# Even and odd attention heads on separate halves of TensorE's rows, scores alternating between two banks

**Trace summary.** How to read it: one execution, slowest core, us unless ns; L and a number is a source line. 1 busy time by engine, 2 the same in 40 slices (tenths; PEclk the granted TensorE clock), 3 DMA queues, 4 the chain that set the end, 5 groups by cost and what they waited for, 6 DMA issues and landing times.

```text
span 1939.3 us, 28131 instructions
## 1 busy us (share of the span) xinstructions
PE 1838.0 (95%) x11226; PEld 1016.8 (52%) x11227; DVE 628.5 (32%) x1509; ACT 376.8 (19%) x612; POOL 0.3 (0%) x5
## 2 busy tenths in 40 slices
PE   7999999999999999999579999999999999999994
PEld 6555888754444444443165568886544444444431
DVE  3944212153322222222348442121543222222223
ACT  2024411021111111111120344110211111111110
POOL 0000000000000000000000000000000000000000
PEclk9999999999999999999889999999999999999997
DMA  8433243545999999999274332535469999999991
GB/s 276 154 130 126 92 174 130 217 170 231 390 406 402 403 398 409 406 399 404 83 238 151 125 129 87 189 115 217 186 256 405 400 409 393 401 410 396 405 396 67
DMA packets 118606, 522.41 MB, mean 269 GB/s; under 512 B 9220, under 2 KB 27652, under 8 KB 68424
## 3 DMA queue, kind: packets, MB, share of 16 engines
q1 hardware_dynamic: 118472, 520.54, 68.8%
HBM read 519.47 MB, written 1.05 MB: 268 GB/s over the span
## 4 chain that ended last, share of the span: by engine, by line
PE 90%; DMA 4%; DVE 3%; issue 1%; SPq 1%; ACT 1%; PEldq 1%; PEld 0%; POOLq 0%; DVEq 0%; ACTq 0%
PE ps L1002 22%; PE ps L592 18%; PE ps L600 15%; PE ps L1011 12%; PE ps L982 6%; PE ps L1043 6%; DMA arena<-in_w_in_dram 2%; DMA arena<-in_moe_w_dram 2%; PE ps L723 1%; PE ps L965 1%; PE ps L969 1%; PE ps L746 1%; PE ps L932 1%; PE ps L893 1%; PE ps L1028 1%
## 5 line engine op out<-in xcount | busy, mean ns | idle before, releaser
L1002 PE MATMUL ps<-arena,wide 128*32 128x512 f32 x4096 | 454.0, 595 | 0.0
L1002 PEld LDWEIGHTS ps<-arena,wide 128*32 128x32 f32 x4096 | 134.6, 110 | 306.2 <-issue 306.1
L592 PE MATMUL ps<-wide,arena 128*128 128x256 f32 x1152 | 264.5, 391 | 11.6 <-DMA arena<-in_w_in_dram 11.6
L592 PEld LDWEIGHTS ps<-wide,arena 128*128 128x128 f32 x1152 | 224.3, 196 | 46.3 <-issue 11.0
L1011 PE MATMUL ps<-arena,PT 128*32 128x512 f32 x2048 | 246.2, 598 | 2.0 <-DMA arena<-in_moe_w_dram 2.0
L1783 DVE SCALAR_TENSOR_TENSOR y_slots<-ps,slot_gate,y_slots 128x512 fp32r<-128x512 f32 x128 | 96.0, 750 | 282.3 <-ACT y_slots L1316 282.3
L1043 PE MATMUL ps<-y_slots,pickT 128*128 128x512 f32 x512 | 152.2, 419 | 15.6 <-DVE y_slots L1783 15.6
L1316 ACT ACTIVATE y_slots<-ps,slot_gate 128x512 fp32r<-128x512 f32 x128 | 88.1, 688 | 359.1 <-PE ps L1011 359.1
L600 PE MATMUL ps<-arena,wide 128*128 128x512 f32 (+1 forms) x384 | 156.0, 562 | 0.0
L1773 DVE TENSOR_TENSOR PT<-ps,PT 128x256 f32<-128x256 f32 x64 | 27.2, 425 | 353.6 <-ACT PT L1311 353.6
L1043 PEld LDWEIGHTS ps<-y_slots,pickT 128*128 128x128 f32 x512 | 87.0, 190 | 83.8 <-issue 52.0
(11 more groups left out here) (261 smaller groups left out, 1329.6 us busy)
## 6 DMA issues: line engine op xcount, KB each, us to landing
arena<-in_moe_w_dram SPq DMA_DIRECT2D x384, 1024.0 KB, 11.0
arena<-in_w_in_dram SPq DMA_DIRECT2D x16, 2048.0 KB, 8.1
third<-in_w_in_dram SPq DMA_DIRECT2D x12, 2048.0 KB, 9.0
arena<-in_w_in_dram SPq DMA_DIRECT2D x8, 1024.0 KB, 9.4
arena<-in_ret_w_o_dram SPq DMA_DIRECT2D x4, 2048.0 KB, 10.4
arena<-in_shared_w_dram SPq DMA_DIRECT2D x6, 1024.0 KB, 9.7
arena<-in_conv_w_pw_dram SPq DMA_DIRECT2D x2, 2048.0 KB, 7.8
third<-in_nsa_w_k_dram SPq DMA_DIRECT2D x2, 2048.0 KB, 8.6
```

Of the source, the lines that this page charges most:

```text
L592: last = pe.matmul(out[:, i * T:(i + 1) * T], w[:, k, c * P:(c + 1) * P], act[:, k, :], start=(k == 0), stop=(k == kc - 1))
L1002: last = pe.matmul(ps[i * SEAT:(i + 1) * SEAT, 6, :], xg[:, p // BATCH % 2, k, s:s + SEAT], w13[:, k, :, :], start=(k == 0), stop=(k == KD ...
```

**Starting point.**

- median of 3 runs: 1942.2 us (1938.63 to 1943.65)
- profiled execution: time, span: 1941.58 us, 1939.3 us
- granted TensorE clock, mean: 0.978
- PE busy: 1838.0 us, 95%
- PE weight loads (PEld) busy: 1016.8 us, 52%
- DVE, ACT busy: 628.5 us (32%), 376.8 us (19%)
- chain that ended last: PE 90%, DMA 4%, DVE 3%
- of it by line: L1002 22%, L592 18%, L600 15%, L1011 12%, ... L723 1%, L746 1%

**Computes.**

```python
def nsa(q, kc, vc, ks, vs, kw, vw, gl, pos, ...):      # B=1, T=256, G=2, HPG=4, DH=64
    q = (rope(q.reshape(B, T, NSA_HEADS, DH), pos, inv) * (DH ** -0.5)).reshape(B, T, G, HPG, DH)
    ...
    k_cmp = rope(compress(kc, pe_k, w1_k, w2_k), pos[:, end], inv)       # 15 keys per group
    s = jnp.einsum("btghd,bngd->bghtn", q, k_cmp).astype(jnp.float32)
    p = jnp.where(cmp_ok, jax.nn.softmax(jnp.where(cmp_ok, s, NEG), axis=-1), 0.0)
    o_cmp = jnp.einsum("bghtn,bngd->btghd", p.astype(v_cmp.dtype), v_cmp)
    ...                      # selected (ks, vs) and window (kw, vw): scores, mask, softmax, values
        sc = jnp.einsum("bqghd,bsgd->bghqs", qb, kb).astype(jnp.float32)
        pr = jax.nn.softmax(jnp.where(ok, sc, NEG), axis=-1)
        return jnp.einsum("bghqs,bsgd->bqghd", pr.astype(vb.dtype), vb)
    ...
    gates = jax.nn.sigmoid(gl).reshape(B, T, G, HPG, NSA_N_BRANCH)
    o = gates[..., 0, None] * o_cmp + gates[..., 1, None] * o_slc + gates[..., 2, None] * o_win
    return o.reshape(B, T, NSA_HEADS * DH) @ w_o
```

**Modification.** Queries are turned two heads at a time: `nqT` holds even heads on partitions 0 to 63 and odd heads on 64 to 127. The selected and window keys are written to both halves, by `pe.matmul` against the identity in place of `pe.transpose` (the keys and values to be compressed are turned by `pe.matmul` too, on one half); `k_cmpT` likewise. The score matmuls of even and odd heads alternate, even heads into bank 2 (6 for the compressed branch), odd ones into bank 3 (7). E, PT and den then hold a group's heads in the order 0, 2, 1, 3, and masks, values and outputs are indexed to match. ACT copies the queries in two pieces of 128 partitions, before four of 64. The diff, but for a blank line:

```diff
@@ -189,11 +188,12 @@
         qkT = wide[:, 1, :].rearrange("p (h i t) -> p h i t", h=RH, i=2)
         nq_buf = wide[:, 2, :]
         norm = sb("norm", [P, 4, D])
-        nqT = nq_buf[0:DH, :].rearrange("p (t h q) -> p t h q", t=TT, h=NH)
+        nqT = nq_buf[:, 0:TT * KC * P].rearrange("p (t k q) -> p t k q", t=TT, k=KC)
         with ExitStack() as mixer:
             E, nk_buf = [mixer.enter_context(nc.sbuf_tensor(n, [P, 2, 4 * T], F32)) for n in ("E", "nk_buf")]
         x_parts = [sb(n, [P, TT, KD, P], F32R) for n in ("x_hi", "x_lo")]
-        nkT, cT = [nk_buf[0:DH, i, :].rearrange("p (v g t) -> p v g t", v=2, g=NG) for i in range(2)]
+        nkT, cT = [nk_buf[rows, i, :].rearrange("p (v g t) -> p v g t", v=2, g=NG)
+                   for i, rows in enumerate((slice(0, P), slice(0, DH)))]
 
         shared_buf = sb("shared_buf", [P, max(CB * NG * NCMP, KC * (TAPS - 1 + T))])
         blocks_kv = shared_buf[:, 0:CB * NG * NCMP].rearrange("p (v c g n) -> p v c g n", v=2, c=CB // 2, g=NG)
@@ -209,7 +209,7 @@
         hidT = sb("hidT", [P, 2, 2, NG * NCMP])
         hid = PT[:, 0:CHID]
         k_cmp = sb("k_cmp", [NG * NCMP, DH])
-        k_cmpT = sb("k_cmpT", [DH, NG * NCMP])
+        k_cmpT = sb("k_cmpT", [P, NG * NCMP])
         v_cmp = sb("v_cmp", [NCMP, NG, DH])
         pcT = yT[0:NCMP, :, :].rearrange("p k t -> p (k t)").rearrange("p (t h q) -> p t h q", t=TT, h=NH)
         Ec = sb("Ec", [P, TT, NH, NCMP])
@@ -653,18 +653,17 @@
 
                 pe.wait_ge(nsa_roped, 1)
                 for t in range(TT):
-                    for g in range(NG):
-                        for h in range(HPG):
-                            c = N_NQ + (g * HPG + h) * DH
-                            last = pe.transpose(ps[0:DH, 4 + t * NG + g, h * P:(h + 1) * P], z[:, t, c:c + DH], ident)
+                    for k in range(KC):
+                        last = pe.transpose(ps[:, 4 + t, k * P:(k + 1) * P], z[:, t, N_NQ + k * P:N_NQ + (k + 1) * P], ident)
                 last.then_inc(nq_turned, 1)
                 z_block("rv0", 0)
-                pe.wait_ge(nq_ready, 4)
+                pe.wait_ge(nq_ready, TT)
                 for b, off in enumerate((N_KS, N_KW, N_KC, N_VC)):
                     for g in range(NG):
                         for t in range(TT):
-                            last = pe.transpose(ps[0:DH, 4 + b, (g * TT + t) * P:(g * TT + t + 1) * P],
-                                                z[:, t, off + g * DH:off + (g + 1) * DH], ident)
+                            for half in range(2 if b < 2 else 1):
+                                last = pe.matmul(ps[half * DH:(half + 1) * DH, 4 + b, (g * TT + t) * P:(g * TT + t + 1) * P],
+                                                 z[:, t, off + g * DH:off + (g + 1) * DH], ident, start=True, stop=True)
                 last.then_inc(nk_turned, 1)
                 pe.wait_ge(conv_normed, 1)
                 for k in range(KC):
@@ -718,10 +717,11 @@
                     keys = (t + 1) * P
                     if u >= 1:
                         pe.wait_ge(at_masked, u)
-                    for h in range(HPG):
-                        c = h * keys
-                        last = pe.matmul(ps[:, 2 + c // BANK, c % BANK:c % BANK + keys],
-                                         nqT[:, t, g * HPG + h, :], nkT[:, br, g, 0:keys], start=True, stop=True)
+                    for j in range(HPG // 2):
+                        for odd in range(2):
+                            rows = slice(odd * DH, (odd + 1) * DH)
+                            last = pe.matmul(ps[:, 2 + odd, j * keys:(j + 1) * keys], nqT[rows, t, g * HPG // 2 + j, :],
+                                             nkT[rows, br, g, 0:keys], start=True, stop=True)
                     last.then_inc(at_scores, 1)
 
                 def turn_probs(u):
@@ -741,10 +741,11 @@
                     if u >= 1:
                         pe.wait_ge(at_o_taken, u)
                     off = (N_VS, N_VW)[br] + g * DH
-                    for h in range(HPG):
+                    for i in range(HPG):
+                        h = 2 * (i % 2) + i // 2
                         for kc in range(t + 1):
                             last = pe.matmul(ps[:, 6, h * DH:(h + 1) * DH],
-                                             PT[:, (kc * HPG + h) * P:(kc * HPG + h + 1) * P],
+                                             PT[:, (kc * HPG + i) * P:(kc * HPG + i + 1) * P],
                                              z[:, kc, off:off + DH], start=(kc == 0), stop=(kc == t))
                     last.then_inc(at_o, 1)
 
@@ -824,16 +825,18 @@
                 merge_gate(1, 2)
 
                 pe.wait_ge(kv_cmp_ready, 1)
-                pe.transpose(ps[0:DH, 7, 0:NG * NCMP], k_cmp[:, :], ident[0:NG * NCMP, 0:NG * NCMP]) \
-                    .then_inc(k_cmp_turned, 1)
+                for half in range(2):
+                    last = pe.matmul(ps[half * DH:(half + 1) * DH, 7, 0:NG * NCMP], k_cmp[:, :],
+                                     ident[0:NG * NCMP, 0:NG * NCMP], start=True, stop=True)
+                last.then_inc(k_cmp_turned, 1)
                 merge_gate(1, 3)
 
                 pe.wait_ge(k_cmp_ready, 1)
                 for t in range(TT):
                     for h in range(NH):
-                        g = h // HPG
-                        last = pe.matmul(ps[:, 6, (t * NH + h) * NCMP:(t * NH + h + 1) * NCMP], nqT[:, t, h, :],
-                                         k_cmpT[:, g * NCMP:(g + 1) * NCMP], start=True, stop=True)
+                        g, rows, at_h = h // HPG, slice(h % 2 * DH, (h % 2 + 1) * DH), (t * KC + h // 2) * NCMP
+                        last = pe.matmul(ps[:, 6 + h % 2, at_h:at_h + NCMP], nqT[rows, t, h // 2, :],
+                                         k_cmpT[rows, g * NCMP:(g + 1) * NCMP], start=True, stop=True)
                 last.then_inc(cmp_scores, 1)
                 pe.wait_ge(yT_act, 1)
                 pe.wait_ge(yT_dve, 1)
@@ -1176,13 +1179,12 @@
 
                 act.wait_ge(nq_turned, 1)
                 for t in range(TT):
-                    for g in range(NG):
-                        c.done(act.activation(nqT[:, t, g * HPG:(g + 1) * HPG, :].rearrange("p h q -> p (h q)"),
-                                              ps[0:DH, 4 + t * NG + g, :], ACT.Copy, scale=DH ** -0.5), nq_ready)
+                    c.done(act.activation(nqT[:, t, :, :].rearrange("p k q -> p (k q)"), ps[:, 4 + t, :], ACT.Copy,
+                                          scale=DH ** -0.5), nq_ready)
                 z_block("rv0", 0)
                 act.wait_ge(nk_turned, 1)
                 for b in range(2):
-                    copy(nkT[:, b, :, :].rearrange("p g t -> p (g t)"), ps[0:DH, 4 + b, :], nk_act)
+                    copy(nkT[:, b, :, :].rearrange("p g t -> p (g t)"), ps[:, 4 + b, :], nk_act)
                 act.wait_ge(conv_turned, 1)
                 for k in range(KC):
                     c.done(act.activation(conv_y[:, k, :], ps[:, 2 + k // 2, (k % 2) * T:(k % 2 + 1) * T], ACT.Silu,
@@ -1256,7 +1258,7 @@
                 merge_gate(1, 1, ACT.Sigmoid)
                 merge_gate(1, 2, ACT.Sigmoid)
                 act.wait_ge(k_cmp_turned, 1)
-                copy(k_cmpT[:, :], ps[0:DH, 7, 0:NG * NCMP], k_cmp_ready)
+                copy(k_cmpT[:, :], ps[:, 7, 0:NG * NCMP], k_cmp_ready)
                 merge_gate(1, 3, ACT.Sigmoid)
                 act.wait_ge(cmp_shifted, 1)
                 c.done(act.activation(Ec[:, :, :, :], Ec[:, :, :, :], ACT.Exp), cmp_exp)
@@ -1504,9 +1506,9 @@
                     if u >= 2:
                         dve.wait_ge(at_turned, u - 1)
                     e = E[:, u % 2, 0:HPG * keys].rearrange("p (h k) -> p h k", h=HPG)
-                    sc = banks(2, 2)[:, 0:HPG * keys].rearrange("p (h k) -> p h k", h=HPG)
-                    mk = mask[:, 2 * P - keys:2 * P].unsqueeze(1).to_broadcast([P, HPG, keys])
-                    tt(e, sc, mk, ALU.add, at_masked)
+                    sc = ps[:, 2:4, 0:2 * keys].rearrange("p a (j k) -> p a j k", j=2)
+                    mk = mask[:, 2 * P - keys:2 * P].unsqueeze(1).unsqueeze(1).to_broadcast([P, 2, 2, keys])
+                    tt(e.rearrange("p (a j) k -> p a j k", a=2), sc, mk, ALU.add, at_masked)
                     do(dve.tensor_reduce(negmax[:, (u % 2) * HPG:(u % 2 + 1) * HPG], e, AX.X, ALU.max, negate=True),
                        at_max)
 
@@ -1515,11 +1517,14 @@
                     dve.wait_ge(at_o, u + 1)
                     w = coef[:, 0:HPG]
                     do(dve.reciprocal(w, den[:, u, :]))
-                    tt(w, w, gate3[:, t, g * HPG:(g + 1) * HPG, br + 1], ALU.mult)
+                    by_parity = w.rearrange("p (a j) -> p a j", a=2)
+                    tt(by_parity, by_parity, gate3[:, t, g * HPG:(g + 1) * HPG, br + 1].rearrange("p (j a) -> p a j", a=2),
+                       ALU.mult)
                     o = nsa_out[:, t, g * HPG * DH:(g + 1) * HPG * DH]
```

(11 more changed lines are left out.)

**After the run.** New time over old: 0.9903, so faster.

The changed kernel takes 1919.82 us (median of 8 runs, 1915.44 to 1928.64) against 1939.88 us before (8 runs, 1935.05 to 1946.34). The ratio is 0.9903, 95% interval 0.9881 to 0.9926: faster by 19 us or 1%.

The account below looks back on a forecast made before the run. TensorE was taken to bound the kernel where the change acts. Scores 9.4 plus queries 1.8, less keys 7.1 and compressed key 0.6, gave 3.5 us saved: 1938.5 us, range 1929 to 1948.

Parts of the forecast that it names:

- PE bounds this stretch: Where the change acts, TensorE's pieces follow each other without idle time, so PE's savings and costs count in full.
- The ring's DMA: The one DMA on the chain starts only when PE gives up a ring slot; PE savings ahead bring it forward.
- the two halves overlap: Score matmuls on separate row halves were expected to overlap, as those on separate column strips already do.
- the sum for the attention scores: Attention scores, both layers: 24.1 us falls to 14.7 us for 128 records, 9.4 us saved.
- The ground given for it: Matmuls on separate column strips already overlap: 4096 records of 595 ns fill only 454 us.
- the rate: Weights load record by record, no faster than the compressed scores' 3.67 / 32 = 0.115 us a record.
- these scores gain nothing: Compressed scores, already at 0.115 us a record, were to gain nothing.
- the keys: Turning keys: 16 transposes in 1.75 us become 24 float32 matmuls in 5.3 us, 7.1 us more in all.
- The queries: Turning queries: 8 transposes in place of 16 halve 1.75 us, 1.8 us saved in two layers.
- the compressed key: The doubled k_cmp was estimated to add 0.6 us.
- The alternative named in the forecast: If loads on both halves overlap too, short units and compressed scores also drop; saving nears 10 us, 1932 us.

**Why the prediction missed: the halves also share out the weight loads, and the clock rose.**

The forecast was 1938.5 us in a range of 1929 to 1948, a gain of 3.5 us and most likely too small to see (3.5 us off the 1942.2 us it started from is 1938.7). The kernel went from 1939.9 to 1919.8 us, ratio 0.9903 (0.9881 to 0.9926). The main cause is that float32 matmuls on partitions 0 to 63 and 64 to 127 run at the same time: with all attention scores put on the lower half alone, and nothing else changed, the kernel took 1931.8 us and the units went back from 0.65 and 1.06 to 1.09 and 1.92 us. Of the gain of 19 us, the touched matmuls carry 11.5 by their durations, 8.0 more than forecast, and a higher granted clock about 5, by a line fitted to the runs. With 11.5 us alone the forecast would have read about 1931 us, inside its range; the clock and a rest of about 2 us took the result out of it.

- That PE bounds this stretch and its savings count in full was right. The ring's DMA in layer one moved forward by 5.3 us, 4.0 of them saved by the touched matmuls ahead of it and 1.3 there before the first of them, and it took 9.56 us as before (9.55).
- That the two halves overlap was right, and the sum for the attention scores (9.4 us) was close to the 10.4 us measured. The ground given for it was thinner than it looked: 4096 records of 595 ns on column strips fill only 454 us, but records overlap on the whole array too, as the page before has it:

```profile
L592 PE MATMUL ps<-wide,arena 128*128 128x256 f32 x1152 | 264.5, 391 | 11.6 <-DMA arena<-in_w_in_dram 11.6
```

These 1152 records of 391 ns are 450 us in 264.5. What speaks for the strips is the factor, 5.4 there against 1.7 here.

- The step that failed is the rate: 0.115 us a record was taken from the compressed scores before as a floor that weight loads set one after another, whatever half they go to. It was the rate of one half. With two halves the compressed scores fell from 3.67 to 1.89 us a layer, 0.059 us a record, and the trace has the weight loads of the two halves start 0.007 us apart, pair after pair. The forecast said that these scores gain nothing; they gave 3.6 us. The Trainium skill, page "TensorE: Matmul & The Clock Gate", section "The mechanism", says that weight loads overlap matmuls in flight only when the row groups differ. By that rule the compressed scores, which hardly stream, should gain from two halves; the trace agrees, with 0.059 against 0.115 us a record.
- The same step failed for the keys, whose two copies go to two column halves. The keys were priced at 7.1 us more and cost 3.8. The 48 records took 3.64 us, 0.076 each, where 0.109 had been assumed. Sixteen of them write one half of the columns; at the 0.109 us of the transposes before they make 1.75 us, which leaves 0.059 us for each of the 32 that alternate between column halves. The trace bears this split out: the first 32 records start in pairs every 0.109 us, the last sixteen one by one every 0.109 us.
- The queries (1.8 us) were right; the compressed key cost 0.2 us and not 0.6.
- The alternative named in the forecast, loads that overlap too and a saving of 10 us, had the mechanism and nearly the direct size (11.5 us), but it was not made the forecast, and it left out the clock.
- The clock was not in the sum at all, and that is the second step that failed. The three kernels with the compressed scores alternating had a mean granted clock of 0.9808 (27 runs), the two with them in order 0.9784 (13 runs), the kernel before 0.9780 (24 runs). Within the kernels a clock lower by 0.001 goes with 1.84 us more, so the difference to before, 0.0028, is worth 5.2 us.
- That the order of the compressed scores moves the clock is shown by runs. Putting only these scores in order cost 6.2 us in one pair of kernels and 8.7 us in another, where their own durations at full clock account for 2.7 (3.25 against 1.89 us a layer) and the lower clock for 3.1 and 4.9. In the traces the clock fell from 2.4 to 1.2 GHz within these scores, with PE busy, in three layers of four, and the gate blocks behind took up to 17.0 us in place of 14.0. With the scores alternating or in small groups it fell there or just behind in one layer of ten.
- Where the kernel before lost its clock is less clear. In its one trace only 1.7 us of full-speed time are missing just behind the compressed scores of the second layer; other drops lie later, and some of them stand in traces of the changed kernel too. Why the clock falls there was not told apart.
- 1.6 to 2.5 us of the gain stay unassigned; the runs of one kernel spread by 7 to 13 us.

The order of issue, which gives the change its name, mattered less than thought. Attention scores of two even heads and then two odd ones took 1921.0 us, no different. For the compressed scores, four matmuls of a half in a row took 1.34 us for 16 records, against 0.95 at the alternating rate, and eight in a row 3.25 us for 32, against 1.89; only four records overlapped at each switch. With two banks but all attention scores on one half nothing was gained, so the banks alone do not do it. Whether they are needed was not tried: no run let the two halves write into one bank.

**What to carry to other kernels.**

When float32 matmuls contract over 64 rows and PE bounds the stretch, put half of them on the other 64 partitions, as here into another bank: it helped those that stream 256 columns (1.92 to 1.06 us) and those that stream 15 (3.67 to 1.89 us) alike, and switching halves every one or two matmuls was enough. A rate read from matmuls on a single half or strip is no floor for two; before it is used as one, ask which resource it is the rate of. And if the granted clock falls in a stretch of tiny matmuls on a busy PE, compare it over several runs with and without a shortening of that stretch: here the clock was worth as much again as the matmuls' own 2.7 us, or more.

**What the runs showed of the hardware.**

- Float32 matmuls of 64 rows and 128 weight columns: 0.115 us a record on one half and 0.059 on two with 15 columns to stream; 0.136 and 0.081 with 128; 0.24 and 0.133 with 256. These are means over a whole line or unit, its start included.
- PE overlaps the halves across about four records: groups of four records ran at 0.064 us a record, groups of eight at 0.084, groups of sixteen at 0.102 (3.25 us for 32). With four records hidden at the one switch, 28 x 0.115 = 3.2 us were to be expected.
- In a unit issued even, even, odd, odd with 256 columns, all eight records took 1.07 us, where one half needs 0.24 us a record. The Trainium skill, page "TensorE: Matmul & The Clock Gate", section "The mechanism", has matmuls start and end strictly in program order. By that the first odd record would start behind three even ones and the unit last (3 + 4) x 0.24 = 1.7 us. The measured 1.07 us decides: the other half's matmuls do not wait their turn there.
- The granted clock fell from 2.4 to 1.2 GHz while PE was busy all the time, 2.7 us into compressed scores in order: the mean over 280 to 300 us was 0.83, where the changed kernel with the scores alternating had 1.00.
